# The first 512 rows' output projection, norm and transposes spread among the second dense attention stage's groups, in a decoder layer on eight cores

## The diff under test

Of the 16 W_o row blocks, the first four (the first 512 rows, whose mixed inputs are complete after the dilated heads) move from order_ffn into the second dense stage. From group 36 of the stage on, every 54 groups, one row block begins: one product of 512 columns in every second group, 16 in all, into banks 6 and 7 (pair 3); then VectorE adds the residual, squares and sums; ScalarE takes logarithm and exponential five and six groups later; GpSimd scales, and the eight transposes come 42 groups after the block began. For this the second dense stage's scores use pairs 0 and 1 alone (SPA), and its "tq" transposes use pair 3 at set places. Both halves of W_o are now loaded ahead of the first part of W_ff1, and the six residual blocks "lx" are loaded at the second head of the stage in place of the last, ahead of that head's order to load the next head (the "lb" step). In order_ffn blocks 4 to 15 remain; seven of the eight products of each half of blocks 4 and 5 are issued ahead of the last "tq". The first three loads of W_ff2 come after blocks 9, 11 and 13 in place of 5, 9 and 13.

```diff
@@ -299,6 +299,10 @@
     return out
 
 
+EARLY = 4
+EARLY_AT, EARLY_STEP = 36, 54
+
+
 def order_attention(O, tiles, lag):
 
 
@@ -316,14 +320,46 @@
         if first:
             fi[f] = O.nth("fb" if kind == "b" else "fa")
 
-    def turn_back(end):
+    def turn_back(end, M):
         t = O.nth("tq")
+        if M:
+            O.add("tq", t, 3, last_use.get(3))
+            last_use[3] = ("t", t + 1)
+            O.later(1 if end else 2, lambda: O.add("tc", t, 3))
+            return
         p = 3 if end else SPB[turns["b"] % len(SPB)]
         turns["b"] += 1
         ready = last_use.get(p)
         last_use[p] = ("t", t + 1)
         O.add("tq", t, p, ready)
         O.later(1 if end else 2, lambda: O.add("tc", t, p))
+
+    def mixed_rows(i, at):
+
+        half, f = at // 8, at % 8
+        if f == 0:
+            b = 6 + half
+            u = O.use(b)
+            bank[i, half] = (b, u)
+            ready = last_use.get(3) if half == 0 or i == 0 else None
+            if half:
+                last_use[3] = ("w", bank[i, 0][1] + 1)
+            ready_of[i, half] = ready
+        b, u = bank[i, half]
+        O.add("wm", i, half, f, b, u, ready_of[i, half])
+        if f == 7:
+            O.add("we", i, half, b, u)
+            if half:
+                O.add("hy", i)
+                O.later(5, lambda: O.add("hl", i))
+                O.later(6, lambda: O.add("hr", i))
+
+    def rows_back(i):
+        u = O.use(6)
+        O.add("htr", i, 6, u, last_use.get(3))
+        last_use[3] = ("w", u + 1)
+
+    bank, ready_of = {}, {}
 
     def score(k):
         kind, load, M, h, f, unit, first, last = groups[k]
@@ -333,7 +369,7 @@
                     O.later(6, lambda what=what: O.add(*what))
                 else:
                     O.add(*what)
-        banks = SPB if kind == "b" else SPA
+        banks = SPB if kind == "b" and not M else SPA
         p = banks[turns[kind] % len(banks)]
         turns[kind] += 1
         ready = last_use.get(p)
@@ -354,8 +390,10 @@
             O.add("oq", fi[f], int(last), k, p)
         if last and kind == "b":
             end = k == len(groups) - 1
-            if h % 2:
-                O.later(1 if end else 3, lambda: turn_back(end))
+            if h % 2 and not M:
+                O.later(3, lambda: turn_back(False, 0))
+            elif end:
+                O.later(2, lambda: turn_back(True, 1))
         elif last and kind == "f":
             O.add("of", fi[f], k, p, M)
         elif last:
@@ -365,6 +403,8 @@
             O.later(10, lambda: O.add("rb", d))
             O.later(14, lambda: O.add("fm", d, M, h))
 
+    second = next(k for k in range(len(groups)) if groups[k][0] == "b" and groups[k][2])
+    turned = 4
     score(0)
     score(1)
     for k in range(len(groups) + lag):
@@ -377,6 +417,16 @@
                 O.add("mb", k, O.nth("mb"), unit)
         if k >= lag:
             value(k - lag)
+        i, at = divmod(k - second - EARLY_AT, EARLY_STEP)
+        if k < len(groups) and 0 <= i < EARLY:
+            if at < 32:
+                if at % 2 == 0:
+                    mixed_rows(i, at // 2)
+            elif at == 34 and (k - second - lag) // 64 > turned - 4:
+                turn_back(False, 1)
+                turned += 1
+            elif at == 42:
+                rows_back(i)
         O.turn()
 
 
@@ -399,7 +449,7 @@
     bring(("b", _h - 3, 0), ("lb", _h))
 bring(("n", 3, 0), ("lb", 8))
 bring(("n", 3, 1), ("lb", 9))
-bring(("b", 15, 1), ("lx",))
+bring(("b", 9, 1), ("lx",))
 for _k, _tile in enumerate([("b", 1, 0), ("b", 3, 0), ("b", 6, 0), ("b", 7, 0)]):
     bring(_tile, ("lt", _k))
 for _k in range(2):
@@ -417,18 +467,26 @@
 
 
 def order_ffn(O):
-    for i in range(16 + 3):
+    begun = {}
+    for i in range(EARLY, EARLY + 2):
+        for half in range(2):
+            begun[i, half] = O.ring("wo", PB)
+            O.add("wo", i, half, *begun[i, half], 0, 7)
+    O.settle()
+    for i in range(EARLY, 16 + 3):
         if i < 16:
             for half in range(2):
-                b, u = O.ring("wo", PB)
-                O.add("wo", i, half, b, u)
+                if (i, half) in begun:
+                    O.add("wo", i, half, *begun[i, half], 7, 8)
+                else:
+                    O.add("wo", i, half, *O.ring("wo", PB), 0, 8)
             O.add("hx", i)
-        if i >= 3:
+        if i >= EARLY + 3:
             b, u = O.ring("T", TB)
-            O.add("htr", i - 3, b, u)
+            O.add("htr", i - 3, b, u, None)
         O.turn()
-        if i in (5, 9, 13):
-            O.add("w2", i // 4 - 1)
+        if i in (9, 11, 13):
+            O.add("w2", (i - 9) // 2)
     for g in range(3, 8):
         O.add("w2", g)
     for c in range(4):
...
@@ -642,8 +700,8 @@
 
         KVh = [dict(K=KV[i % 2]["K"][:, 2048 * (i // 2):2048 * (i // 2 + 1)], V=KV[i % 2]["V"][:, 16 * (i // 2):16 * (i // 2 + 1), :],
                     Q=KV[i]["Q"] if i < 2 else Qx[i - 2]) for i in range(4)]
+        osb = [A.f32(1024, parts=65) for _ in range(NOSB)]
         pb3 = [r3(A.b16(1024), 512) for _ in range(6)]
-        osb = [A.f32(1024, parts=65) for _ in range(NOSB)]
         obq3 = [r3(A.b16(1024), 128) for _ in range(2)]
         den_at = A.top
         den = [A.f32(8) for _ in range(2)]
@@ -676,6 +734,8 @@
         rl = [t.bitcast(F32) for t in xs_c]
         late = W2b3[:, 4:16, :].rearrange("p a b -> p (a b)").bitcast(F32)
         wt = [late[:, i * 1024:(i + 1) * 1024] for i in range(6)]
+        xs_e = [W2b3[:, i, :] for i in range(2)]
+        hsq = W2b3[:, 2:4, :].rearrange("p a b -> p (a b)").bitcast(F32)
         A.top = base
         hid3 = r3(A.b16(32 * 512), 512)
         assert A.top <= mix_end
@@ -824,7 +884,7 @@
         def pair_ready(q, ready):
 
             if ready:
-                q.wait_ge({"e": e_done, "o": oc_done, "q": oq_done, "t": tq_done}[ready[0]], ready[1])
+                q.wait_ge({"e": e_done, "o": oc_done, "q": oq_done, "t": tq_done, "w": free[6]}[ready[0]], ready[1])
 
         def head_buf(load):
             return KVh[load % 4] if load < 8 else KV[load % 2]
@@ -934,35 +994,56 @@
                     for i in range(8):
                         mm = e.transpose(pst[:, i * 128:(i + 1) * 128], obq3[t % 2][:, i, :], ident)
                     mm.then_inc(tq_full, 1)
+                elif k == "wm":
+                    _, i, half, f, b, u, ready = t
+                    if f == 0:
+                        q.wait_ge(fm_done, 2 * (n_div - 2))
+                        q.wait_ge(tq_done, 4)
+                        q.wait_ge(wo_in, 32)
+                        q.wait_ge(free[b], u)
+                        pair_ready(q, ready)
+                    mixed = (mixA3 if f < 4 else mixB3)[:, f % 4, i * 128:(i + 1) * 128]
+                    mm = e.matmul(ps[b], lhsT=mixed, rhs=Wo3[:, f, half * 512:(half + 1) * 512],
+                                  start=(f == 0), stop=(f == 7))
+                    if f == 7:
+                        mm.then_inc(full[b], 1)
                 else:
                     pe_c(q, e, t)
 
         def w2_rows(f):
             return W2a3[:, f, :] if f < 8 else W2b3[:, f - 8, :] if f < 24 else W2c3[:, f - 24, :]
+
+        def xs_of(i):
+            return (xs_e if i < EARLY else xs_c)[i % 2]
 
         def pe_c(q, e, t):
             k = t[0]
             if k == "wo":
-                _, i, half, b, u = t
+                _, i, half, b, u, f0, f1 = t
                 q.wait_ge(e_done, n_groups)
                 q.wait_ge(fm_done, 2 * n_div)
-                q.wait_ge(tq_done, 8 if i >= 8 else 4)
+                q.wait_ge(tq_done, 8 if f1 == 8 else 7)
                 q.wait_ge(wo_in, 32)
-                q.wait_ge(free[b], u)
-                for f in range(8):
+                if f0 == 0:
+                    q.wait_ge(free[b], u)
+                for f in range(f0, f1):
                     mixed = (mixA3 if f < 4 else mixB3)[:, f % 4, i * 128:(i + 1) * 128]
                     mm = e.matmul(ps[b], lhsT=mixed, rhs=Wo3[:, f, half * 512:(half + 1) * 512],
                                   start=(f == 0), stop=(f == 7))
-                mm.then_inc(full[b], 1)
+                if f1 == 8:
+                    mm.then_inc(full[b], 1)
             elif k == "htr":
-                _, i, b, u = t
-                q.wait_ge(oc_done, n_out)
-                q.wait_ge(oq_done, 32)
+                _, i, b, u, ready = t
+                if i < EARLY:
+                    pair_ready(q, ready)
+                else:
+                    q.wait_ge(oc_done, n_out)
+                    q.wait_ge(oq_done, 32)
                 q.wait_ge(hs_done, i + 1)
                 q.wait_ge(free[b], u)
                 pst = ps[b].bitcast(BF16)
                 for kk in range(8):
-                    mm = e.transpose(pst[:, kk * 128:(kk + 1) * 128], xs_c[i % 2][:, kk * 128:(kk + 1) * 128], ident)
```

(55 more changed lines are left out.)

## The computation

```python
def reference(x, ...):
    # head group A: 8 heads, dilated sliding windows; head group B: 8 heads, dense causal
    out_a = dilated_attention(qa, ka, va, rel_bias).reshape(b, s, WIDTH_A)
    out_b = causal_block_attention(qb, kb, vb).reshape(b, s, WIDTH_B)
    mixed = jnp.concatenate([out_a, out_b], axis=-1)
    h = h + jnp.einsum('bse,ed->bsd', mixed, w_o)          # 1024 x 1024
    hn = rms_norm(h, norm_ffn_g)
    hid = jnp.square(jax.nn.relu(jnp.einsum('bsd,df->bsf', hn, w_ff1)))
    h = h + jnp.einsum('bsf,fd->bsd', hid, w_ff2)
    return h
```

## Where the time went without the edit

| | |
|---|---|
| time, median of 3 | 1423.91 us (1423.12 to 1428.98) |
| profiled execution: its own time | 1425.9 us |
| profiled execution: span of the slowest core | 1424.3 us |
| spans of the eight cores | 1413.5 to 1424.3 us, granted clock 0.971 to 0.980 |
| TensorE busy | 1227.8 us (86%) |
| ScalarE busy | 737.2 us (52%) |
| VectorE busy | 492.5 us (35%) |
| chain that ended last | PE 67%, ACT 14%, issue 7%, DVE 4%, DMA queues and DMA 5% |

### Its profile

The page is one execution under the profiler, slowest core; times in us unless marked ns, Lnnn a source line. Parts: engine busy times, 40 slices in busy tenths (PEclk is TensorE's granted clock), DMA queues, the critical chain, the costliest instruction groups (busy, mean ns, idle before and its releaser), DMA issues.

```text
span 1424.3 us, 26200 instructions; the slowest of 8 cores (1413.5 to 1424.3 us)
## 1 busy us (share of the span) xinstructions
PE 1227.8 (86%) x8730; PEld 638.2 (45%) x8888; DVE 492.5 (35%) x916; ACT 737.2 (52%) x1341; POOL 244.8 (17%) x294
## 2 busy tenths in 40 slices
PE   2878888888987767999787787898999999999998
PEld 1344444444443444444454554454444444444443
DVE  6535445445543333442111111364312411411420
ACT  3545645655555977777799999533301301310310
POOL 4152151151160301254220000032000000000000
PEclk9998999999998999999999999999999999999999
DMA  9973973864669840343699314289611011002001
GB/s 196 175 116 87 153 102 96 156 94 109 75 82 158 255 94 24 106 137 105 133 147 178 86 44 132 88 231 232 101 60 60 0 45 74 1 30 89 1 30 59
DMA packets 106755, 147.54 MB, mean 104 GB/s; under 512 B 35389, under 2 KB 79421, under 8 KB 105856
## 3 DMA queue, kind: packets, MB, share of 16 engines
q1 hardware_dynamic: 77296, 104.90, 32.9%
q0 software_dynamic: 29328, 40.96, 16.3%
HBM read 126.00 MB, written 45.89 MB: 121 GB/s over the span
## 4 chain that ended last, share of the span: by engine, by line
PE 67%; ACT 14%; issue 7%; DVE 4%; SPq 3%; DMA 2%; POOL 1%; ACTq 0%; DVEq 0%; another core or an unknown queue 0%; POOLq 0%
PE pp L974 16%; PE pp L984 15%; ACT arena L1113 9%; PE pp L884 5%; PE pp L954 4%; PE pp L735 4%; PE pp L721 4%; PE pp L897 3%; PE pp L743 3%; PE pp L857 2%; PE pp L807 2%; PE pp L862 2%; PE pp L925 2%; PE pp L702 1%; PE pp L710 1%
## 5 line engine op out<-in xcount | busy, mean ns | idle before, releaser
L1113 ACT ACTIVATE arena<-pp,arena 128x1024 bf16<-128x1024 f32 (+7 forms) x384 | 294.3, 924 | 22.1 <-PE pp L884 14.6
L1139 ACT ACTIVATE arena<-pp 128x512 f32<-128x512 f32 x128 | 76.4, 597 | 316.1 <-PE pp L974 314.4
L974 PE MATMUL pp<-arena 128*128 128x512 bf16 x1003 | 223.1, 382 | 1.1
L984 PE MATMUL pp<-arena 128*128 128x512 bf16 x1004 | 220.6, 379 | 1.1
L884 PE MATMUL pp<-arena 128*128 128x512 bf16 (+3 forms) x587 | 170.9, 355 | 53.8 <-ACT arena L1113 37.9
L974 PEld LDWEIGHTS pp<-arena 128*128 128x128 bf16 x1024 | 100.8, 98 | 122.5 <-issue 3.3
L984 PEld LDWEIGHTS pp<-arena 128*128 128x128 bf16 x1024 | 100.2, 98 | 120.8
L925 PE MATMUL pp<-arena 128*128 128x65 bf16 x2176 | 132.7, 196 | 19.1 <-DVE arena L1370 6.3
L925 PEld LDWEIGHTS pp<-arena 128*128 128x128 bf16 x2176 | 114.6, 99 | 73.1 <-issue 23.4
L1411 DVE TENSOR_TENSOR arena<-arena 128x512 bf16<-128x512 f32 x128 | 88.7, 693 | 137.3 <-ACT arena L1139 137.3
L721 PE MATMUL pp<-arena 128*128 128x512 bf16 x368 | 92.5, 395 | 13.6 <-DVE arena L1243 6.3
(11 more groups left out here) (159 smaller groups left out, 1470.1 us busy)
## 6 DMA issues: line engine op xcount, KB each, us to landing
arena<-xr SPq DMA_DIRECT2D x48, 512.0 KB, 9.2
arena<-w_ff POOLq DMA_DIRECT2D x16, 1024.0 KB, 26.2
h_d<-arena SPq DMA_DIRECT2D x16, 512.0 KB, 8.9
arena<-h_d SPq DMA_DIRECT2D x16, 512.0 KB, 3.6
out<-arena SPq DMA_DIRECT2D x16, 512.0 KB, 2.6
vf_d<-arena SPq DMA_DIRECT2D x128, 32.5 KB
va_d<-arena SPq DMA_DIRECT2D x8, 520.0 KB
vb_d<-arena SPq DMA_DIRECT2D x8, 520.0 KB, 15.8
```

What stands on the lines that cost most here:

```text
L974: mm = e.matmul(ps[b], lhsT=W13[:, kk, f * 128:(f + 1) * 128], rhs=hnT4[:, c, kk, :], start=(kk == 0), stop=(kk == 7))
L984: mm = e.matmul(ps[b], lhsT=hid3[:, f, j * 128:(j + 1) * 128], rhs=w2_rows(f)[:, half * 512:(half + 1) * 512], start=(f == 0), stop=(f == 31))
L1113: e.activation(out=pf[:, i0 * 128:1024], in_=pairs[p][:, i0 * 128:1024], func=AF.Exp, scale=rkB3[:, n, h:h + 1]).then_inc(e_done, 1)
L1139: e.activation(out=rl[n % 2], in_=ps[b], func=AF.Relu).then_inc(free[b], 1)
```

## A guess before measuring

ScalarE was taken to pace the second dense stage, TensorE the W_o blocks. From 1423.9 us, minus 16.5, plus 5 (two-pair loop), 4 (extra work among narrow groups) and 4 (load stall): about 1420.4, predicted 1420.5 us, range 1408 to 1434.

## Measured

Change in run time: +0.4%.

The changed kernel takes 1429.03 us (median of 18 runs) beside 1422.87 us for the kernel before (median of 18): a ratio of 1.004, 95% interval 1.003 to 1.005. It is about 6 us slower. A minority of its runs, at 1521 us or more, had one die of the chip at a lower clock; they are left out of the ratio.

What follows compares the result with a forecast made beforehand.

Steps and rivals of the forecast that it cites:

- What leaves the W_o part: W_o part: four blocks of 3.9 us and most of TensorE's 1.03 us transpose wait go, about 16.5 us in all.
- TensorE has room for the 64 products among the groups: Second dense stage: the 64 products are hidden among full groups, TensorE being busy 16.18 of 20.00 us.
- the price of the two-pair loop: Second dense stage, narrow groups of eight heads: scores tied to the exponential two groups earlier cost 5 us.
- the loop was said to just fit: Second dense stage, groups of 1024 queries: the two-pair loop just fits twice 1.01 us.
- the loop's time: Groups of 256 queries: exponential, handover, scores, handover take 1.17 us, against 1.03 us for two exponentials.
- The 0.25 us put for its two handovers: Loop of 256 queries: an estimate of about 0.25 us for both handovers, within 1.17 us.
- The norm steps, transposes and products among narrow groups: Second dense stage: extra products, transposes and VectorE's norm steps, where they fall among narrow groups, cost 4 us more.
- the residual loads ahead of the third head's operands: Second dense stage: 3 MB of early loads delay the third head's operands past need, counted as 4 us.
- its strongest way to the other side: Third head stalls 12 us and the two-pair loop costs 12 us, giving about 1435 us; slower had chance 0.23.

## Review

### Why the prediction was wrong

It said 1420.5 us, so a little faster or no change; the kernel became slower, 1429.0 against 1422.9 us. **The main cause is the loss of the third pair of score banks: giving the second dense stage two pairs and nothing else made the kernel before 1.05% slower (1.008 to 1.0131) and that stage 13.3 us longer**, which eats nearly all of the 15.2 us that the change takes out of the W_o part. On top come four waits of ScalarE for VectorE's norm steps: with those steps seven groups later, the changed kernel took 1.001 of the time of the kernel before (0.9998 to 1.0023), so it was level with it and still not faster.

The balance of the two traces, in us:

```
W_o part behind the dense stage           69.1 -> 53.9      -15.2   (all eight cores)
two score pairs in place of three                           +13.3   (run with that alone)
logarithm too close behind VectorE's sum                     +4.1   (run with it later, net)
start of the dense stage, second half of W_o                 +0.9   (traces)
rest: eight short activations of 0.2 us, and other waits     +2.3   (traces, not separated)
dense stage in all                      219.7 -> 240.3      +20.6
sum                                                          +5.4
```

Part of the rest is TensorE's clock. Behind the longest of the four waits TensorE stood for 2.24 us. Around the end of that standstill, at the start of the fifth head, the granted clock fell from 1.00 to 0.50 on all eight cores, which is 1.2 in place of 2.4 GHz (0.87 over the window of 803 to 830 us on the slowest core, 1.00 in the kernel before). The distance between two full exponentials went from 1.00 to as much as 1.41 us up to three times there, worth 0.4 to 1.2 us on seven cores and less on the eighth. Neither the kernel before nor the one with two pairs alone has such a fall at that place; with the norm steps seven groups later, where TensorE stands for 1.28 us there, seven cores have it. That the standstill causes it is read from the traces, not tried. TensorE on the slowest core:

```profile
807.75 0.26 PE L944 MATMUL pp<-arena 128*128 128x128 bf16 x1 [2.24 <-ACT arena L1194]
808.49 0.63 PE L944 MATMUL pp<-arena 128*128 128x512 bf16 x1 [0.29 <-issue]
```

- What leaves the W_o part was put at 16.5 us: four blocks of 3.9 us and the wait at the last transposes. It was 15.2 us. The right size, 1.3 us too high; one wait of 0.94 us for the last copy stayed, now in the middle of the products.
- That TensorE has room for the 64 products among the groups held: leaving out 56 of them changed the dense stage from 240.3 to 240.1 us. In its own records TensorE was 85% busy there, and the extra 0.22 us in every second group fell into waits for ScalarE.
- The step that failed is the price of the two-pair loop, put at 5 us and measured at 13.3 us. The loop itself was drawn rightly: exponential, handover, scores, handover, and back to the exponential on the same pair. The size was wrong since the pace before was read off the wrong number. For 256 queries the profile gave 6.2 us for 12 exponentials, and 6.2/12 = 0.52 us was taken as the distance between two. But two of one width follow each other, and busy time is the union of overlapping records: the second of a pair begins 0.39 us after the first and lasts 0.64 us, so the pair covers 1.03 us. By start times the distance was 0.405 us. With two pairs it became 0.520 us. So the loop cost 2 x 0.115 us per head for that width alone, and for 640, 512, 384 queries 0.084, 0.110 and 0.137 us a group. Over a head that is 1.66 us (26.68 to 28.34), where 5 us for eight heads is 0.63; of the 1.66 the 18 full groups, where the loop was said to just fit, pay 0.34.
- The other way round, the loop's time was put too high from the same rows: 0.65 us was the length of an exponential's record with three pairs; with two pairs it is 0.470 us, and 2 x 0.52 = 1.04 us is the true loop of 256 queries where 1.17 was worked out. The 0.25 us put for its two handovers was near: it is 0.30 us. Both errors come from taking the length of overlapping records for work done. The Trainium skill says in "ScalarE: Activation LUTs", section "What ACT_TABLE_LOAD costs", that back-to-back activations overlap by about 93 ns; the trace agrees in kind: in the changed kernel full exponentials of 1106 ns that wait for nothing start 0.996 us apart, an overlap of 0.110 us.
- The norm steps, transposes and products among narrow groups were put at 4 us. The norm steps' place alone cost 4.1 us, and the rest above 2.3 us. The mechanism was not among narrow groups only. In all four places ScalarE waited (1.05, 1.96, 1.02 and 0.92 us), since VectorE needs 0.69 us for the residual, 1.23 us for the squares and 1.22 us for their sum after the last product, and ScalarE's logarithm stood in its order five groups behind. Seven groups more took these four waits away, 4.95 us, and gave back 4.1 us: in one place TensorE and ScalarE now waited for a mask that VectorE makes only after the squares and their sum, and that took back 1.0 to 1.8 us.
- That the residual loads ahead of the third head's operands would delay that head, 4 us in the sum, did not happen. The exponentials around its first group start 1.01, 1.00, 1.01 us apart in the changed kernel as before. The residual loads were issued 11 us ahead of the operands. The last operand landed 14.2 to 16.1 us after its issue on the eight cores (median 14.8), where it took 12.9 to 15.3 us (median 13.9) before, and on the slowest core that was 6 us ahead of the head's first exponential.
- That the forecast missed by no more than 8.5 us is in part luck: the 4 us for this stall, which never came, stood against 8.3 us too few for the two-pair loop. The prediction had named a loop of 12 us as its strongest way to the other side, but together with a stall of 12 us.
- Left out of the sum was the start of the stage. ScalarE waits there until the dilated heads' last output is combined: 6.07 us before, 7.38 us now. Two pairs alone account for 0.4 us (the longest distance between two exponentials there went from 7.21 to 7.62 us); with the change it is 8.50 us. The other 0.9 us goes with one more load issue on GpSimd, in front of the multiply that all wait for. That cause is read from the traces, not tried:

```profile
689.28 1.85 POOL L1650 DMA_DIRECT2D arena<-w_o  x2 [16.64 <-PE pp L957]
691.11 0.90 POOL L1651 DMA_DIRECT2D arena<-w_ff  x1
692.07 5.46 POOL L1614 TENSOR_TENSOR arena<-arena 64x512 bf16<-64x512 f32 x4
694.89 1.28 DVE L1462 TENSOR_TENSOR arena<-pp,arena 65x512 f32<-65x512 f32 x2 [9.43 <-POOL arena L1614]
```

In the kernel before there was one issue for W_o of 0.95 us in this place, and VectorE waited 8.12 us.

Three parts of the change stay without a run of their own: the early products of blocks 4 and 5, the moved residual loads, and the second half of W_o loaded earlier.

### What to carry to other kernels

Filling an engine's idle time with other work needs more than time on that engine: it also takes buffers, and a score bank taken from a producer-consumer ring can cost nearly all that the hidden work gives (here 13.3 of 15.2 us). When a ring shrinks from three to two, compare the round trip (consumer, handover, producer, handover) with twice the distance between consumer starts, and do it for the smallest tile, where the work shrinks and the handovers don't. Take that distance from start times, not from busy time over count. And a tiny step on the limiting engine belongs well behind the chain that feeds it, counted in time and not in groups. The same holds on the engine that runs the chain: what stands behind it in its order, here a mask, comes late too.

### What the runs showed of the hardware

- ScalarE at two score pairs: each 128 queries more lengthen an exponential by 0.107 us (363, 470, 577, 684, 790, 897, 1006, 1114 ns), so 0.84 ns per column over some 0.26 us of start and end.
- One handover takes 0.1 to 0.2 us: in the two-pair loop of 256 queries, 1.04 us less 0.47 us and 0.27 us leaves 0.30 us for two of them. With two pairs that part of the loop bears directly on the time; with three pairs ScalarE had no idle time before the exponentials of 896 to 128 queries.
- The Trainium skill, in "Perfetto Trace Analysis", section "Matmuls", says that independent matmul groups should rotate through different PSUM banks so that the evacuation of one overlaps the matmuls of the next. Here rotation over two pairs still overlapped, and still lost 13.3 us to rotation over three.
- Loads of 3 MB issued 11 us ahead of 1.5 MB of operands, in a stretch with the DMA engines full, delayed the last of the operands by about 1 us (medians of 14.8 and 13.9 us from issue to landing on eight cores).
- Around the end of a standstill of 2.24 us in the changed kernel's stage, TensorE's granted clock fell from 1.00 to 0.50 on all eight cores, and at that clock a score product of 512 columns took 0.63 us where it takes 0.38.
